# An expert-FFN encoder kernel whose last two experts, last sums and final norm are put in another order

## The chip, the cores and the metric

The kernel runs on one core of one Trainium2 chip. The metric is the device time of one execution in microseconds; a time quoted for a kernel is the median of its runs. The stretch that the profiler records (the span) is slightly shorter than that time.

## What is computed

One layer of an encoder over 256 frames of width 1024: a token mixer, a cross-attention into 256 memory tokens, and then a top-4-of-32 expert FFN, with a residual add after each, and an RMSNorm at the end. All arrays are float32. The part that this case is about is the expert FFN and the last norm; in the reference, with the blocks of sorted tokens written as what they amount to:

```
for e in range(32):                       # tok, g: the frames routed to e and their gates
    gu    = hn[tok] @ w_gate_up[e] + b_gate_up[e]          # 1024 -> 2048
    x_glu = minimum(gu[:, :1024], 7.0)
    x_lin = clip(gu[:, 1024:], -7.0, 7.0)
    act   = (x_lin + 1) * (x_glu * sigmoid(1.702 * x_glu))
    y     = act @ w_down[e] + b_down[e]                    # 1024 -> 1024
    acc   = acc.at[tok].add(y * g[:, None])
out = rmsnorm(h + acc, g_final)           # x * rsqrt(mean(x * x) + 1e-5) * gain
```

Each expert's weights are 12 MB, so the FFN alone reads 384 MB.

## The kernel before

The front (mixer, attention, router) takes the first part of the run and is not touched. Then the kernel walks through the experts 0 to 31. An expert has six weight chunks of 2 MB: c0 to c3 are quarters of `w_gate_up`, c4 and c5 halves of `w_down` (`expert_source`, L288). Chunk number n = 6·expert + c runs from 0 to 191 and goes into slot n mod 11 of a ring of 11 slots in SBUF. SyncE (SP) alone issues these loads, in the order of n, each as soon as chunk n − 11 has been used (L372 to L375; the semaphore `chunks_used` counts chunks that TensorE has finished). The gain of the last norm, `gfin` (512 KB, the same row for each partition), is issued behind the last chunk, when its place in the ring is free (L376).

For an expert s, up to 64 frames are gathered into the rows of a tile, and TensorE (PE) works in this order, written out by hand for all 32 experts (L808 to L821):

- `gate_up(s)` (L739): a bias matmul, then 16 matmuls for each of c0 to c3 into PSUM banks 0 and 1. Between c0 and c1 comes `scatter(s-1)` (L793): eight matmuls that spread the former expert's output over the frames, the first half of the frames into banks 4 and 5, the second into banks 2 and 3.
- `gather(s+1)` (L724), `turn_gates(s)` (L761), `bias_down(s)` (L775, bank 3), `turn_act(s)` (L768, the activated tile transposed), `turn_tokens(s+1)` (L733).
- `down(s)` (L781): 16 matmuls for each of c4 and c5 into bank 3.

VectorE (DVE) prepares the next expert's selection, computes the activation in four steps (`activate`, L1357 to L1366; the sigmoid between them is ScalarE's, L1011), scales the next expert's frames (L1353) and adds the scattered rows to `acc` (`add_back`, L1368, two additions of 128x1024, one for each half of the frames). ScalarE (ACT) copies PSUM tiles to SBUF through one helper at L843: the gathered frames, the gates, the transposed activation (`act_out`) and the output (`y_out`, which waits for both down chunks). ACT and DVE do the experts in hardware loops. The helper `more_rounds` (L304) stands behind them on each engine: a branch at L308 over a block for experts with more than 64 frames, which this input does not have.

The end, after the last expert: `scatter(31)`, the two additions, on DVE the branch of `more_rounds`, on ACT for each half of the frames a sum of squares (L854) and a root (L1049), on DVE a Newton step of four small instructions for 1/root (L1066 to L1069) and two multiplications by rstd and `gfin` (L1427), for one half of the frames after the other. SP stores each of the four results of 128x512 when it is ready (L388).

The order of the end on TensorE and on VectorE, in the code:

```python
                down(s, ring_chunk)                 # L820, s = 31 at last
            scatter(E - 1)                          # L821
...
            for c in range(TC):                     # L1421, DVE
                dve.wait_ge(end_squares, c + 1)
                dve.wait_ge(end_root, c + 1)
                newton(end_linked, 5, c)
                for half in range(2):
                    dve.scalar_tensor_tensor(out=out_rows[:, c, part], in0=acc[:, c, part], ...)
```

Of the kernel before, what the change touches and what calls it, by code (L numbers as in the profile page):

```python
# [27 lines left out]
P = 128  # L28
# [64 lines left out]
def program(nc, x, mem, g_mix, w_in, w_pool, pool_scale, conv_w, w_out, g_xattn, g_mem, w_q, w_k,  # L93
            w_v, w_o, g_moe, w_router, b_router, w_gate_up, b_gate_up, w_down, b_down, g_final, out):
    with ExitStack() as ctx:
# [47 lines left out]
        sel = at("sel", 173, [P, TC, CAP])  # L143
        selg = [at(f"selg{i}", 173.5 + i, [P, TC, 2, CAP]) for i in range(2)]
# [38 lines left out]
        bank_xg, bank_y = 2, 3  # L183

# [40 lines left out]
        end_root, end_out = sem("end_root"), sem("end_out")  # L225
# [70 lines left out]
        GFIN_AFTER = max(n for n in range(TOTAL) if n % RING == RING - 2)  # L296
        gfin = at("gfin", {9: 176}[SLOT_ORDER[RING - 2]], [P, D])
# [6 lines left out]
        def more_rounds(eng, most, body):  # L304
# [3 lines left out]
            with eng.If(most > CAP):  # L308
                for b in range(1, ROUNDS):
# [9 lines left out]
        def _(sp):  # L319
# [52 lines left out]
            for n in range(RING, TOTAL):  # L372
# [11 lines left out]
            for c in range(TC):  # L384
                for half in range(2):
                    part = slice(half * HALF, (half + 1) * HALF)
                    sp.wait_ge(end_out, 2 * c + half + 1)
# [63 lines left out]
        def _(pe):  # L451
# [323 lines left out]
            def bias_down(par):  # L775
                for half in range(2):
                    pe.matmul(ps[CAP * half:CAP * (half + 1), bank_y, :], onehot[par][:],
# [3 lines left out]
            def down(s, wait_chunk):  # L781
                pe.wait_ge(aT_ok, s + 1)
                for h in range(DOWN):
                    w = wait_chunk(GATE_UP + h)
                    for r in range(4):
                        lhsT = actT[:, r * P + CAP * h:r * P + CAP * (h + 1)]
                        for half in range(2):
                            mm = pe.matmul(ps[CAP * half:CAP * (half + 1), bank_y, :], lhsT,  # L788
                                           w[:, r * D + half * HALF:r * D + (half + 1) * HALF], start=False,
                                           stop=(h == DOWN - 1 and r == 3), skip_group_check=True)  # L790
                    mm.then_inc(chunks_used, 1)

            def scatter(s):  # L793

                pe.wait_ge(y_ok, s + 1)
                for t in range(TC):
                    for half in range(2):
                        rws = slice(CAP * half, CAP * (half + 1))
                        mm = pe.matmul(ps[:, (4 if t == 0 else 2) + half, :], g_sb[rws, t * P:(t + 1) * P],  # L799
                                       y_sb[rws, :], start=True, stop=True, skip_group_check=True)  # L800
                    mm.then_inc(sc_full, 1)
# [6 lines left out]
            for s in range(E):  # L808
                def ring_chunk(c, s=s):
                    return expert_chunk(pe, s * PER_EXPERT + c)  # L810
# [3 lines left out]
                gate_up(s, s % 2, ring_chunk, between=scatter_last)  # L814
# [5 lines left out]
                down(s, ring_chunk)  # L820
            scatter(E - 1)  # L821

            def again(b, e, k):
                s = k + E
                def ring_chunk(c):
                    pe.wait_ge(big_full[c], k * 16 + 16 * (len(range(c, TOTAL, RING)) + 1))
# [10 lines left out]
            more_rounds(pe, most, again)  # L837
# [3 lines left out]
        def _(act_e):  # L841
# [167 lines left out]
            def sigmoid(s):  # L1009
                act_e.wait_ge(glu_ok, s + 1)  # L1010
                act_e.activation(sig[:], glu[:], ACT.Sigmoid, scale=ALPHA).then_inc(sig_ok, 1)  # L1011

            def gates_out(s):
                act_e.wait_ge(gT_full, s + 1)
                copy(g_sb[:], ps[:, bank_t[1], 0:SEQ], g_ok)

            def act_out(s):
                act_e.wait_ge(aT_full, s + 1)
                copy(actT[:], ps[:, bank_t[1], :], aT_ok)

            def y_out(s):
                act_e.wait_ge(chunks_used, s * PER_EXPERT + PER_EXPERT)
                copy(y_sb[:], ps[:, bank_y, :], y_ok)
# [4 lines left out]
            with act_e.Fori(0, E) as s:  # L1028
# [4 lines left out]
                y_out(s)  # L1033

            def again(b, e, k):
# [5 lines left out]
                y_out(s)  # L1041
            k = more_rounds(act_e, most, again)

            fetch_table(ACT.Sqrt)
            for c in range(TC):
# [3 lines left out]
                act_e.activation(stat[:, 4, 1, c:c + 1], stat[:, 4, 0, c:c + 1], ACT.Sqrt, bias=eps[:]).then_inc(end_root, 1)  # L1049


        @block.vector
        def _(dve):
# [303 lines left out]
            def activate(s):  # L1357
                dve.wait_ge(chunks_used, s * PER_EXPERT + GATE_UP)
# [7 lines left out]
                dve.tensor_tensor(act[:], lin[:], sig[:], ALU.mult).then_inc(act_ok, 1)  # L1366

            def add_back(s, before=acc):  # L1368
                for t in range(TC):
                    b = 4 if t == 0 else 2  # L1370
# [16 lines left out]
            def prepare_and_activate(s, par):  # L1387
                select(s + 1, s + 1, par)
                normalise_selected(s + 1)
                weigh(s + 1, s + 1, par)  # L1390
                activate(s)
                tokens_out(s + 1, par)
            prepare_and_activate(0, 1)
            add_back(0, before=h_rows)
            prepare_and_activate(1, 0)
            with dve.Fori(1, E // 2) as turn:
                e0 = turn * 2
                for u in range(2):
                    add_back(e0 + (u - 1))
                    prepare_and_activate(e0 + u, (u + 1) % 2)  # L1400
            add_back(E - 1)

            def again(b, e, k):
# [5 lines left out]
                activate(s)  # L1409
                add_back(s)  # L1410
            k = more_rounds(dve, most, again)
# [7 lines left out]
            dve.wait_ge(gfin_in, 16)  # L1419
# [30 lines left out]
```

## Time and profile before

| | us |
|---|---|
| median of 3 runs | 1128.85 (1128.48 to 1129.29) |
| the profiled execution | 1128.38 |
| its span | 1126.6 |
| mean granted share of TensorE's clock | 0.998 |

The profiled execution lasts 1.8 us longer than its span, and is 0.5 us shorter than the median. In the profile, times inside the span count from its start. TensorE is busy for 95% of the span, VectorE for 30%, ScalarE for 17%; the DMA engines are busy for 93.5% of it with the data queue alone. A busy share is no proof of what sets the end: the views to read are the waits of TensorE for a chunk, the rate of the DMA queue, and the chain of waits at the end.

### The profile page before, as it was taken

To read this page: it belongs to the slowest core of one execution; us is meant where nothing else is said; L and a number is where in the kernel's file an instruction comes from. 1 tells how busy PE (TensorE), PEld (TensorE's weight loads), DVE (VectorE), ACT (ScalarE), POOL (GpSimd) and SP (SyncE) were. 2 spreads that over 40 slices of the span, in tenths; PEclk is the share of its full clock that TensorE was granted. 3 is DMA by queue.
4 is the path that set the end of the run, shared out by engine and by line. 5 is a ranking of instruction groups with operands and counts; after the bars stand their busy time and mean duration, and the time that the engine had idled before them with its cause. 6 is when DMAs were issued, how large, how long until landed. Compare 5 with 4: busy or idle time off the path is not lost.

```text
span 1126.6 us, 12882 instructions
## 1 busy us (share of the span) xinstructions
PE 1071.1 (95%) x5420; PEld 486.9 (43%) x5421; DVE 341.2 (30%) x606; ACT 193.1 (17%) x322; POOL 24.9 (2%) x57
## 2 busy tenths in 40 slices
PE   8999999999999999999999999999999999999995
PEld 6898998533333333333333333333333323333332
DVE  5566654322222222222222222222222221122223
ACT  6533543201111011000000000000000000000002
POOL 6200000000000000000000000000000000000000
PEclk9999999999999999999999999999999999999999
DMA  9966548799999999999999999999999999999994
GB/s 351 356 219 208 177 183 347 288 429 426 428 427 429 428 428 427 428 428 428 427 427 428 427 429 427 428 428 429 427 428 427 427 427 428 428 429 427 427 427 163
DMA packets 52151, 437.94 MB, mean 389 GB/s; under 512 B 5328, under 2 KB 23168, under 8 KB 27520
## 3 DMA queue, kind: packets, MB, share of 16 engines
q1 hardware_dynamic: 52000, 437.10, 93.5%
q8 instruction: 45, 0.74, 0.3%
q14 instruction: 10, 0.08, 0.0%
q10 hardware_dynamic: 96, 0.02, 0.0%
HBM read 435.47 MB, written 1.05 MB: 387 GB/s over the span
## 4 chain that ended last, share of the span: by engine, by line
PE 62%; DMA 25%; DVE 9%; ACT 2%; issue 1%; DVEq 0%; POOL 0%; POOLq 0%; ACTq 0%
PE ps L754 27%; DMA slot<-in_w_gate_up 25%; PE ps L788 15%; PE ps L495 6%; PE ps L552 5%; PE ps L799 3%; PE ps L772 2%; DVE lin L1363 2%; DVE glu L1366 2%; DVE glu L1359 2%; DVE lin L1360 1%; ACT sig L843 1%; PE ps L518 1%; PE ps L743 1%; PE ps L472 1%
## 5 line engine op out<-in xcount | busy, mean ns | idle before, releaser
L754 PE MATMUL ps<-slot,xT 128*64 128x512 f32 x2048 | 456.9, 595 | 17.1 <-DMA slot<-in_w_gate_up 16.2
L754 PEld LDWEIGHTS ps<-slot,xT 128*64 128x64 f32 x2048 | 142.0, 136 | 310.3 <-issue 266.4
L788 PE MATMUL ps<-slot,sig 128*64 128x512 f32 x1024 | 226.8, 595 | 6.5 <-ACT sig L843 6.5
L1372 DVE TENSOR_TENSOR n_rows<-ps,n_rows 128x1024 f32<-128x1024 f32 x62 | 73.0, 1220 | 355.5 <-PE ps L799 355.5
L788 PEld LDWEIGHTS ps<-slot,sig 128*64 128x64 f32 x1024 | 70.7, 137 | 140.6 <-issue 127.9
L1011 ACT ACTIVATE sig<-glu 128x512 f32<-128x512 f32 x32 | 20.2, 630 | 546.2 <-DVE glu L1359 546.2
L1359 DVE TENSOR_SCALAR glu<-ps 128x512 f32<-128x512 f32 x32 | 22.1, 692 | 275.9 <-PE ps L754 275.9
L1109 DVE TENSOR_TENSOR w_lo<-ring,w_hi 128x1024 fp32r<-128x1024 f32 x56 | 68.5, 1232 | 62.5 <-ACT w_hi L843 61.4
L843 ACT ACTIVATE xg_sb<-ps 128x512 f32<-128x512 f32 x65 | 38.8, 597 | 243.2 <-PE ps L788 230.0
L843 ACT ACTIVATE w_hi<-ring 128x1024 fp32r<-128x1024 f32 x56 | 58.6, 1060 | 59.2 <-PE ps L495 32.1
L799 PE MATMUL ps<-xg_sb,g_sb 64*128 64x512 f32 x256 | 63.6, 615 | 0.7 <-ACT xg_sb L843 0.7
L728 PE MATMUL ps<-h_rows,sel_rstd 128*64 128x512 f32 x264 | 62.3, 592 | 0.6 <-DVE sel_rstd L1340 0.6
L799 PEld LDWEIGHTS ps<-xg_sb,g_sb 64*128 64x128 f32 x256 | 22.0, 186 | 41.8 <-issue 40.2
L772 PE MATMUL ps<-ident,glu 128*128 128x128 f32 x128 | 23.9, 310 | 13.8 <-DVE glu L1366 13.8
L1353 DVE TENSOR_TENSOR xT<-ps,gain_moe 128x512 f32<-128x512 f32 x33 | 22.8, 692 | 44.2 <-PE ps L736 44.2
L728 PEld LDWEIGHTS ps<-h_rows,sel_rstd 128*64 128x64 f32 x264 | 18.9, 137 | 37.8 <-issue 37.1
L772 PEld LDWEIGHTS ps<-ident,glu 128*128 128x128 f32 x128 | 17.9, 209 | 23.3 <-DVE glu L1366 23.3
L843 ACT ACTIVATE sig<-ps 128x512 f32<-128x512 f32 x32 | 19.1, 597 | 32.1 <-PE ps L772 32.1
L495 PE MATMUL ps<-hn_hi,w_hi 128*128 128x256 f32 x160 | 23.2, 288 | 0.0
L1363 DVE SCALAR_TENSOR_TENSOR lin<-lin,glu 128x512 f32<-128x512 f32 x32 | 22.1, 692 | 1.2
L1366 DVE TENSOR_TENSOR glu<-lin,sig 128x512 f32<-128x512 f32 x32 | 22.1, 692 | 1.1
L495 PE MATMUL ps<-hn_lo,w_hi 128*128 128x256 f32 x160 | 22.5, 283 | 0.0
(194 smaller groups left out, 701.2 us busy)
## 6 DMA issues: line engine op xcount, KB each, us to landing
slot<-in_w_gate_up SPq DMA_DIRECT2D x128, 2048.0 KB, 36.3
slot<-in_w_down SPq DMA_DIRECT2D x64, 2048.0 KB, 37.3
ring<-in_w_in SPq DMA_DIRECT2D x8, 1024.0 KB, 13.1
ring<-in_w_out SPq DMA_DIRECT2D x4, 1024.0 KB, 11.9
ring<-in_w_k SPq DMA_DIRECT2D x4, 1024.0 KB, 5.5
ring<-in_w_q SPq DMA_DIRECT2D x4, 1024.0 KB, 5.8
ring<-in_w_o SPq DMA_DIRECT2D x4, 1024.0 KB, 5.0
ring<-in_w_v SPq DMA_DIRECT2D x3, 1024.0 KB, 11.9
```

The lines of the kernel that those rows point to most:

```text
L495: mm = pe.matmul(bank[:, (j % 2) * SEQ:(j % 2 + 1) * SEQ], w[:, k, :], src[:, k, :], start=(n == 0 and k == 0), stop=(n == 2 and k == KC - 1),
L552: mm = pe.matmul(ps[:, bank_row[r], :], src[:, k, t * P:(t + 1) * P], w[:, half * HALF:(half + 1) * HALF], start=(n == 0 and k == 0), stop ...
L728: mm = pe.matmul(ps[CAP * half:CAP * (half + 1), bank_xg, :], sel_rstd[:, t, :], h_rows[:, t, half * HALF:(half + 1) * HALF], start=(t == ...
L754: mm = pe.matmul(ps[CAP * half:CAP * (half + 1), bank, :], lhsT, w[:, a * CHUNK + bank * D + half * HALF:a * CHUNK + bank * D + (half + 1) ...
L772: mm = pe.transpose(ps[:, bank_t[1], j * P:(j + 1) * P], act[:].rearrange("s (p r) -> s r p", r=4)[:, j, :], ident[:])
L788: mm = pe.matmul(ps[CAP * half:CAP * (half + 1), bank_y, :], lhsT, w[:, r * D + half * HALF:r * D + (half + 1) * HALF], start=False, stop= ...
L799: mm = pe.matmul(ps[:, (4 if t == 0 else 2) + half, :], g_sb[rws, t * P:(t + 1) * P], y_sb[rws, :], start=True, stop=True, skip_group_chec ...
L843: act_e.activation(dst, src, ACT.Copy).then_inc(done, 1)
L1109: dve.tensor_tensor(w_lo[j % LO_BUFS][:].rearrange("p (k n) -> p k n", **shape), src, w_hi[j % HI_BUFS][:].rearrange("p (k n) -> p k n", * ...
L1359: dve.tensor_scalar(glu[:], ps[:, 0, :], LIMIT, None, ALU.min).then_inc(glu_ok, 1)
L1363: dve.scalar_tensor_tensor(out=lin[:], in0=lin[:], scalar=1.0, in1=glu[:], op0=ALU.add, op1=ALU.mult).then_inc(step_link, 1)
L1372: dve.tensor_tensor(acc[:, t, :].rearrange("p (a n) -> p a n", a=2), ps[:, b:b + 2, :], before[:, t, :].rearrange("p (a n) -> p a n", a=2) ...
```

## The change

- **Order of the last chunks.** The last eight chunk numbers are given out anew: 184 to 187 are expert 31's c0 to c3, 188 and 189 expert 30's c4 and c5, 190 and 191 expert 31's c4 and c5. TensorE does expert 31's gate/up directly after expert 30's activation has been turned, then expert 30's down, with the turn of expert 31's activation between its two halves, then expert 31's down.
- **Buffers.** Expert 31's sigmoid, transposed activation, gates and output get tiles of their own, in ring slots that are free by then, and its down sums in bank 2.
- **The last chunk** comes as four loads of 512 KB with a semaphore each (4 KB per partition, where the chunk has 16 KB), and TensorE waits for each quarter ahead of its four matmuls.
- **Scatters.** Expert 30's and 31's scatters are summed in PSUM: banks 4 and 5 for the first half of the frames, 0 and 1 for the second. Expert 30's first part runs between the two downs, its second part after expert 31's down. One `add_back` serves both.
- **Branch and `gfin`.** DVE waits for `gfin` and takes the branch of `more_rounds` ahead of the last additions, which now stand in the blocks of two branches (L308's block and one for the other case). `gfin` moves to another place in the ring.
- **Norm.** DVE computes `acc_gained` = first half's `acc` times `gfin` after both additions, then both Newton steps; ACT multiplies `acc_gained` by rstd in two pieces (first half of the frames), and DVE does the second half as before.

The diff, cut to its core (names of semaphores, arguments handed through and the block for more rounds are left out):

```diff
+sig_last, g_last = at("sig_last", 112, [P, HALF]), at("g_last", 114, [P, SEQ])
+y_last, acc_gained = at("y_last", 115, [P, HALF]), at("acc_gained", 12, [P, D])
...
+bank_y_last = 2
...
+def chunk_at(n):
+    e, c = n // PER_EXPERT, n % PER_EXPERT
+    if n >= TOTAL - 8 and n < TOTAL - 4:
+        return E - 1, n - (TOTAL - 8)
+    if n >= TOTAL - 4 and n < TOTAL - 2:
+        return E - 2, GATE_UP + n - (TOTAL - 4)
+    return e, c
+place_of = {chunk_at(n): n for n in range(TOTAL)}
+gate_up_used = {e: place_of[e, GATE_UP - 1] + 1 for e in range(E - 2, E)}
+down_used = {e: place_of[e, PER_EXPERT - 1] + 1 for e in range(E - 2, E)}
+GFIN_AFTER = max(n for n in range(TOTAL) if n % RING == 6)
+gfin = at("gfin", 8, [P, D])
+assert SLOT_ORDER[6] == 0 and SLOT_ORDER[(TOTAL - 9) % RING] == 7 and GFIN_AFTER < TOTAL - 8
+tail_in = [sem(f"tail_in{r}") for r in range(4)]
...
+    for n in range(RING, TOTAL - 1):
         sp.wait_ge(chunks_used, n - RING + 1)
-        sp.dma_start(slots[SLOT_ORDER[n % RING]][:], expert_source(n // PER_EXPERT, n % PER_EXPERT)) \
-            .then_inc(big_full[n % RING], 16)
+        sp.dma_start(slots[SLOT_ORDER[n % RING]][:], expert_source(*chunk_at(n))).then_inc(big_full[n % RING], 16)
+    sp.wait_ge(chunks_used, TOTAL - RING)
+    last = w_down[0, bass.ds(E - 1, 1), HALF:2 * HALF, :].rearrange("o (p r) n -> p (o r) n", r=4)
+    for r in range(4):
+        sp.dma_start(slots[SLOT_ORDER[(TOTAL - 1) % RING]][:, D * r:D * (r + 1)], last[:, r, :]).then_inc(tail_in[r], 16)
...
+    def down(s, wait_chunk, last=False, between=None):
         pe.wait_ge(aT_ok, s + 1)
+        act_rows, bank = (sig_last, bank_y_last) if last else (actT, bank_y)
         for h in range(DOWN):
-            w = wait_chunk(GATE_UP + h)
+            w = slots[SLOT_ORDER[(TOTAL - 1) % RING]] if last and h == DOWN - 1 else wait_chunk(GATE_UP + h)
             for r in range(4):
-                lhsT = actT[:, r * P + CAP * h:r * P + CAP * (h + 1)]
+                if last and h == DOWN - 1:
+                    pe.wait_ge(tail_in[r], 16)
+                lhsT = act_rows[:, r * P + CAP * h:r * P + CAP * (h + 1)]
                 for half in range(2):
-                    mm = pe.matmul(ps[CAP * half:CAP * (half + 1), bank_y, :], lhsT,
+                    mm = pe.matmul(ps[CAP * half:CAP * (half + 1), bank, :], lhsT,
                                    w[:, r * D + half * HALF:r * D + (half + 1) * HALF], start=False,
                                    stop=(h == DOWN - 1 and r == 3), skip_group_check=True)
             mm.then_inc(chunks_used, 1)
+            if between is not None and h == 0:
+                between()
+    def scatter_part(s, t, bank, y, gates, first=True, last=True):
+        pe.wait_ge(y_ok, s + 1)
+        for half in range(2):
+            rws = slice(CAP * half, CAP * (half + 1))
+            mm = pe.matmul(ps[:, bank + half, :], gates[rws, t * P:(t + 1) * P], y[rws, :], start=first, stop=last,
+                           skip_group_check=True)
+        mm.then_inc(sc_full, 1)
...
+    for s in range(E - 1):
         def scatter_last(s=s):
             if s > 0:
                 scatter(s - 1)
-        gate_up(s, s % 2, ring_chunk, between=scatter_last)
+        gate_up(s, s % 2, ring_chunk(s), between=scatter_last)
         gather(s + 1)
         turn_gates(s, s % 2)
         bias_down(s % 2)
         turn_act(s)
         turn_tokens(s + 1)
-        down(s, ring_chunk)
-    scatter(E - 1)
+        if s < E - 2:
+            down(s, ring_chunk(s))
+    gate_up(E - 1, (E - 1) % 2, ring_chunk(E - 1))
+    pe.wait_ge(aT_ok, E - 1)
+    turn_gates(E - 1, (E - 1) % 2)
+    bias_down((E - 1) % 2, bank_y_last)
+    down(E - 2, ring_chunk(E - 2), between=lambda: turn_act(E - 1))
+    scatter_part(E - 2, 0, 4, y_sb, g_sb, last=False)
+    down(E - 1, ring_chunk(E - 1), last=True)
+    scatter_part(E - 2, 1, 0, y_sb, g_sb, last=False)
+    scatter_part(E - 1, 0, 4, y_last, g_last, first=False)
+    scatter_part(E - 1, 1, 0, y_last, g_last, first=False)
...
+    with act_e.Fori(0, E - 2) as s:
         sigmoid(s)
         tokens_out(s + 1)
         gates_out(s)
         act_out(s)
-        y_out(s)
+        y_out(s, s * PER_EXPERT + PER_EXPERT)
+    sigmoid(E - 2)
+    tokens_out(E - 1)
+    gates_out(E - 2)
+    act_out(E - 2)
+    sigmoid(E - 1, last=True)
+    gates_out(E - 1, last=True)
+    act_out(E - 1, last=True)
+    y_out(E - 2, down_used[E - 2])
+    y_out(E - 1, down_used[E - 1], last=True)
...
+    act_e.wait_ge(end_rstd, 1)
+    for half in range(2):
+        part = slice(half * HALF, (half + 1) * HALF)
+        act_e.activation(out_rows[:, 0, part], acc_gained[:, part], ACT.Copy,
+                         scale=stat[:, 4, 2, 0:1]).then_inc(end_out[0], 1)
...
+    with dve.Fori(1, E // 2 - 1) as turn:
         e0 = turn * 2
         for u in range(2):
             add_back(e0 + (u - 1))
-            prepare_and_activate(e0 + u, (u + 1) % 2)
-    add_back(E - 1)
+            prepare_and_activate(e0 + u, (u + 1) % 2, (e0 + u) * PER_EXPERT + GATE_UP)
+    add_back(E - 3)
+    prepare_and_activate(E - 2, 1, gate_up_used[E - 2])
+    activate(E - 1, gate_up_used[E - 1], last=True)
+    def add_last():
+        dve.sem_inc(sc_added, TC)
+        add_back(E - 1, second=0)
...
+    dve.wait_ge(gfin_in, 16)
+    def last_and_dummy():
+        add_last()
+        prepare(E, 0)
+        tokens_out(E, 0)
+    more_rounds(dve, most, again, last_and_dummy)
+    with dve.If(most < CAP + 1):
+        add_last()
...
-    dve.wait_ge(gfin_in, 16)
-    dve.wait_ge(sc_added, k * TC + E * TC)
+    dve.tensor_tensor(acc_gained[:], acc[:, 0, :], gfin[:], ALU.mult).then_inc(end_link, 1)
+    ends[0] += 1
+    dve.wait_ge(end_link, ends[0])
     for c in range(TC):
         dve.wait_ge(end_squares, c + 1)
         dve.wait_ge(end_root, c + 1)
         newton(end_linked, 5, c)
-        for half in range(2):
-            part = slice(half * HALF, (half + 1) * HALF)
-            dve.scalar_tensor_tensor(out=out_rows[:, c, part], in0=acc[:, c, part],
-                                     scalar=stat[:, 4, 2, c:c + 1], in1=gfin[:, part], op0=ALU.mult,
-                                     op1=ALU.mult).then_inc(end_out, 1)
+        if c == 0:
+            dve.sem_inc(end_rstd, 1)
+    for half in range(2):
+        part = slice(half * HALF, (half + 1) * HALF)
+        dve.scalar_tensor_tensor(out=out_rows[:, 1, part], in0=acc[:, 1, part], scalar=stat[:, 4, 2, 1:2],
+                                 in1=gfin[:, part], op0=ALU.mult, op1=ALU.mult).then_inc(end_out[1], 1)
```

## Rows read from the trace of the kernel before

**Rows 1.** Busy time, clock and DMA by stretch: the last experts, then 1109 to 1110.

```profile
core 0: us, PE busy (x) PEld busy (x) DVE busy (x) ACT busy (x) POOL busy (x), PEclk, DMA share, GB/s
...
1050.00:1100.00 50.00, 46.73 (x218) 15.49 (x216) 10.12 (x19) 3.29 (x6) 0.00 (x0) 1.00 1.01 428
...
1109.00:1110.00 1.00, 1.00 (x8) 0.35 (x6) 0.00 (x0) 0.00 (x0) 0.00 (x0) 1.00 0.36 147
```

**Rows 2.** Timeline, TensorE: c3 of experts 30 and 31 starts when it lands.

```profile
1070.28 3.65 PE L754 MATMUL ps<-slot,xT 128*64 128x512 f32 x16 [1.25 <-DMA slot<-in_w_gate_up]
...
1099.65 3.65 PE L754 MATMUL ps<-slot,xT 128*64 128x512 f32 x16 [1.24 <-DMA slot<-in_w_gate_up]
```

**Rows 3.** Timeline, SP: issue of chunk 191, of gfin and of the four stores.

```profile
1059.88 4.24 SPq L374 DMA_DIRECT2D slot<-in_w_down  x1
...
1085.34 0.33 SPq L377 DMA_DIRECT2D gfin<-in_g_final  x1
1121.45 3.10 SPq L388 DMA_DIRECT2D out_h<-h_rows  x4
```

**Rows 4.** DMA issues of chunk 191, of gfin, of the four stores: time to landing.

```profile
issues: line engine op xcount, KB each, median us to landing
slot<-in_w_down SPq DMA_DIRECT2D x1, 2048.0 KB, 49.5
...
gfin<-in_g_final SPq DMA_DIRECT2D x1, 512.0 KB, 25.2
...
out_h<-h_rows SPq DMA_DIRECT2D x4, 256.0 KB, 2.1
```

**Rows 5.** Chain of waits, from chunk 189's matmuls on: start us, us, what.

```profile
1103.35 0.69 DVE glu L1359
...
1106.15 0.76 PE ps L772 x4
...
1107.59 7.11 PE ps L788 x32
...
1114.72 0.61 ACT xg_sb L843
...
1115.37 1.15 PE ps L799 x4
...
1116.55 2.37 DVE n_rows L1372 x2
...
1119.07 0.54 issue
...
1119.89 0.17 DVE stat L1066
```

**Rows 6.** Timeline, expert 31: frames (DVE); c0, scatter(30), c1, gates, bias (TensorE).

```profile
1078.04 0.69 DVE L1353 TENSOR_TENSOR xT<-ps,gain_moe 128x512 f32<-128x512 f32 x1 [1.32 <-PE ps L736]
...
1085.56 3.60 PE L754 MATMUL ps<-slot,xT 128*64 128x512 f32 x16
...
1089.10 1.99 PE L799 MATMUL ps<-xg_sb,g_sb 64*128 64x512 f32 x8
...
1091.02 7.40 PE L754 MATMUL ps<-slot,xT 128*64 128x512 f32 x32
...
1104.95 0.44 PE L764 MATMUL ps<-ident,selg 128*128 128x128 f32 x2
...
1105.32 0.41 PE L777 MATMUL ps<-bias,onehot 96*64 96x512 bf16 x2
```

**Rows 7.** ScalarE's copy with a scale for each partition: duration ns min/median/max.

```profile
L930 ACT ACTIVATE v_rows<-ps,stat x4: 670/683/691, 37.2 to 39.0; 128x512 f32<-128x512 f32 x4
```

**Rows 8.** Timeline of the end: table load and squares (ACT), last multiplications (DVE).

```profile
1115.33 1.28 ACT L848 ACT_TABLE_LOAD   x1
...
1117.80 1.06 ACT L854 ACTIVATE h_squares<-n_rows 128x1024 f32<-128x1024 f32 x1 [0.97 <-DVE n_rows L1372]
...
1119.19 1.04 ACT L854 ACTIVATE h_squares<-n_rows 128x1024 f32<-128x1024 f32 x1
...
1120.67 1.41 DVE L1427 SCALAR_TENSOR_TENSOR h_rows<-n_rows,stat,gfin 128x512 f32<-128x512 f32 x2
...
1122.77 1.41 DVE L1427 SCALAR_TENSOR_TENSOR h_rows<-n_rows,stat,gfin 128x512 f32<-128x512 f32 x2
```

**Rows 9.** Busy time by stretch (columns as in Rows 1): while the stores move.

```profile
1125.00:1125.50 0.50, 0.00 (x0) 0.00 (x0) 0.00 (x0) 0.00 (x0) 0.00 (x0) 0.50 1.03 385
```

**Rows 10.** Busy time by stretch (columns as in Rows 1): the front's loads of 4 KB rows.

```profile
5.00:10.00 5.00, 3.56 (x25) 3.12 (x24) 2.48 (x5) 3.54 (x9) 4.27 (x12) 1.00 1.03 415
```

More of the change, by code:

```diff
@@ L302, in load_most, with more_rounds @@
             return eng.value_load(most_i[0:1, 0:1], min_val=0, max_val=SEQ)
-        def more_rounds(eng, most, body):
+        def more_rounds(eng, most, body, first=lambda: None):
             k_reg = eng.alloc_register(f"rounds_{eng.engine.name}")
@@ L308, in more_rounds @@
             with eng.If(most > CAP):
+                first()
                 for b in range(1, ROUNDS):
@@ L791, in down @@
                     mm.then_inc(chunks_used, 1)
-            def scatter(s):
-                pe.wait_ge(y_ok, s + 1)
-                for t in range(TC):
-                    for half in range(2):
[L798 to L801, printed above, removed]
+                    if between is not None and h == 0:
[7 more added lines that the diff above has]
+                mm.then_inc(sc_full, 1)
+            def scatter(s):
+                scatter_part(s, 0, 4, y_sb, g_sb), scatter_part(s, 1, 2, y_sb, g_sb)
             gather(0)
@@ L835, in again, with dummy @@
                 scatter(s)
-            more_rounds(pe, most, again)
+            def dummy():
+                gather(E)
+                turn_tokens(E)
+            more_rounds(pe, most, again, dummy)
         @block.scalar
@@ L1007, in tokens_out, with sigmoid, gates_out, act_out @@
                 copy(xg_sb[:], ps[:, bank_xg, :], xg_ok)
-            def sigmoid(s):
+            def sigmoid(s, last=False):
                 act_e.wait_ge(glu_ok, s + 1)
-                act_e.activation(sig[:], glu[:], ACT.Sigmoid, scale=ALPHA).then_inc(sig_ok, 1)
-            def gates_out(s):
+                act_e.activation((sig_last if last else sig)[:], glu[:], ACT.Sigmoid, scale=ALPHA).then_inc(sig_ok, 1)
+            def gates_out(s, last=False):
                 act_e.wait_ge(gT_full, s + 1)
-                copy(g_sb[:], ps[:, bank_t[1], 0:SEQ], g_ok)
-            def act_out(s):
+                copy((g_last if last else g_sb)[:], ps[:, bank_t[1], 0:SEQ], g_ok)
+            def act_out(s, last=False):
                 act_e.wait_ge(aT_full, s + 1)
[L1019 to L1023, printed above, removed]
+                copy((sig_last if last else actT)[:], ps[:, bank_t[1], :], aT_ok)
+            def y_out(s, used, last=False):
+                act_e.wait_ge(chunks_used, used)
+                if last:
+                    copy(y_last[:], ps[:, bank_y_last, :], y_ok)
+                else:
+                    copy(y_sb[:], ps[:, bank_y, :], y_ok)
             fetch_table(ACT.Sigmoid)
@@ L1365, in activate, with add_back @@
                 dve.wait_ge(sig_ok, s + 1)
-                dve.tensor_tensor(act[:], lin[:], sig[:], ALU.mult).then_inc(act_ok, 1)
-            def add_back(s, before=acc):
+                dve.tensor_tensor(act[:], lin[:], (sig_last if last else sig)[:], ALU.mult).then_inc(act_ok, 1)
+            def add_back(s, before=acc, second=2):
                 for t in range(TC):
-                    b = 4 if t == 0 else 2
+                    b = 4 if t == 0 else second
                     dve.wait_ge(sc_full, s * TC + t + 1)
```

49 lines of the change are left out of this document (21 added, 28 removed).

## The prediction

> **What bounds the kernel now.** First the stretches of busy time [rows 1]: through the last experts the DMA engines are busy all the time and move 428 GB/s, while TensorE (PE) has idle gaps. Then TensorE's timeline [rows 2]: c3 of expert 30 and of expert 31 start when they land, 29.37 us apart. That is six chunks, so a 2 MB chunk lands every 4.9 us, and the loads set the pace up to c3 of the last expert, chunk 189, there at 1099.61. Then the landings [rows 3, 4]: chunk 191 is issued at 1059.88 and lands 49.5 us later, at 1109.4, which the cadence gives too; `gfin` at 1085.34 + 25.2 = 1110.5. The DMA queue is drained at about 1110, and the span ends at 1126.6. Last the chain of waits [rows 5]: from 1099.65 on no load ends a wait. TensorE finishes c3, stands still from 1103.3 to 1106.15 for the activation, turns it, waits for its copy, and does both down chunks from 1107.59 to 1114.70, though c4 was there at about 1104.5. Copy, scatter, additions, branch, norm and stores follow in a row. So the end is a chain of latencies of 27 us behind chunk 189; what shortens it counts in full.
>
> **The loads.** Chunk n is issued when chunk n − 11 has been used. Chunk 191 needs chunk 180, c0 of expert 30, and up to there the order of use is the old one, so I keep the landings: 187 at 1089.8, 188 at 1094.7, 189 at 1099.6, 190 at 1104.5. SP issues five loads where two stood (four quarters and `gfin`), at 0.33 us each when the queue has room [rows 3], with some 25 us of backlog ahead of them. What a quarter costs at landing, no row shows directly. Nearest is `gfin`, also 512 KB in 4 KB pieces: it lands 1.1 us behind chunk 191 [rows 3, 4], which is its bytes at 428 GB/s (1.2 us) with nothing on top. Loads of 4 KB rows in the front run at 415 GB/s [rows 10], 3% under the 428. Farthest is the lone store: 2.1 us for 256 KB [rows 4], of which 0.68 us are data at 385 GB/s [rows 9], so 1.4 us on top if nothing overlapped. I take 1.25 us per quarter, nothing added: the last lands at 1109.5, `gfin` at 1110.7; the other end is rival A. The Trainium skill ("DMA: Bandwidth & Descriptors", Anatomy of one DMA) gives each transfer a fixed 2.0 us besides bytes at 436 GB/s, which speaks against cutting a load into four; by it a quarter would take 3.2 us and the sum would end on the slower side (an estimate of 1133). The landing of `gfin` does not bear that out for loads that queue behind each other.
>
> **TensorE until chunk 189.** Expert 31's frames are scaled at 1078.04 + 0.69 = 1078.7 [rows 6], before as after. Its gate/up now starts there, 3.54 us a chunk (1085.56 to 1089.10), and catches up with the loads: c3, chunk 187, runs from 1089.8 to 1093.5. Turn of the gates and bias, 0.44 and 0.41 [rows 6], end at 1094.4, before chunk 188. The activation takes 2.8 us (1103.35 to 1106.15 [rows 5]), so it is there at 1096.3, beside expert 30's first down half (1094.75 to 1098.4). The turn between the halves, 0.76 [rows 5], ends at 1099.2, and its copy on ACT is hidden by the second half. So TensorE meets chunk 189 at 1099.65 as before, with a margin of 0.4 us; were it used up, the excess would go straight into the end.
>
> **From chunk 189 to the last down matmul.** Before 1099.65 to 1114.70. After: second half of down(30), 3.68, to 1103.33, as c3 did ahead of DVE's start at 1103.35 [rows 2, 5]; copy 0.61 with gaps of 0.06; half a scatter, (1091.02 − 1089.10)/2 = 0.96 [rows 6], to 1104.96 (chunk 190 has landed); down(31) 7.11 [rows 5], to 1112.07. **Gain 2.6.** The quarters don't bind: the fourth is wanted only at about 1111.0. Four waits of TensorE cost between nothing and 0.04 each, the gap behind a release in the chain; I take nothing, since they are over before they are reached. Behind them in TensorE's queue stand only the scatters.
>
> **Scatter and additions.** The copy of expert 31's output is done at 1112.74; beside it TensorE does expert 30's second scatter part until about 1112.97, so 0.2 us of it stick out. The first part of expert 31's scatter takes 1.15, the additions start at 1114.15 instead of 1116.55. **Gain 2.4.** The additions, 2.37, end at 1116.52. One `add_back` fewer lies off the path. The wait for `gfin` and the branch now stand ahead of the additions: 1110.7 and 0.97 (1118.92, where the additions' 2.37 ended, to 1119.89 [rows 5]) give 1111.7, with 2.4 us in hand. ACT's table load of 1.28 [rows 8] starts at 1112.7 and is over before the first square.
>
> **Norm.** The path loses the branch, 0.97, and gets `acc_gained`, a multiplication of 128x1024. No row shows it from SBUF; an addition of that size is 1.2 (half of 2.37), two multiplications of half the size 1.41 [rows 8], ACT's square 1.06. I take 1.2, the same operation with another operator, with 1.06 and 1.41 as ends. The end of the second branch's block costs between nothing, if it falls through, and 0.54, the stall behind the branch taken at 1119.07 [rows 5]; I take nothing, as no jump is needed there. The first Newton step, 0.75 (1119.89 to 1120.64, where the multiplications begin [rows 5, 8]), then ends at 1118.6 with its gaps, instead of 1120.64. **Gain 2.05.** Square and root take 1.39 a half (1117.80 to 1119.19 [rows 8]), so ACT has both halves by about 1118.2.
>
> **Split and stores.** ACT multiplies the first half in two pieces; a copy with a scale takes 0.68 [rows 7], one without 0.61. The first store is issued at 1119.35 (before 1121.45: gain 2.1). DVE does the second Newton step and the last multiplications, 0.77 + 1.41, until 1120.83, where it was 1124.2 before. By DVE's last piece the last store would land at 1120.86 + 2.1 = 1122.95. But four stores are now ready within 1.5 us, and at 0.68 us each [rows 9] the queue needs 2.1 + 3 × 0.68 = 4.1 us from the first issue: 1123.5. This later one sets the end. Before, the last issue began at 1121.45 + 3.10 − 0.34 = 1124.2, landed at 1126.3, and the span ended 0.3 later. After: 1123.5 + 0.3 = **1123.8, gain 2.8**. The split frees more of DVE than the store queue can pass on.
>
> **Sum.** 1128.38 − 2.8 = 1125.6 for an execution like the profiled one. That one lies 0.5 under the median, so the forecast against the median of 1128.85 is **1126.0**. Ends: all costs at their dear end (0.21 for `acc_gained`, 0.54 for the block's end, 0.16 for the waits) leave a gain of 1.9; at the cheap end (0.14, 0.07 for the copy, 0.2 for stores at 428 GB/s, 0.2 for the scatter wholly hidden) 3.4. So this case runs from 1125.4 to 1127.0. A change of 0.2%, 2.26 us, is about what a measurement can tell from none: faster means under 1126.6.
>
> **Rivals.**
> - *A, slower: the quarters and `gfin` pay a fixed cost each.* With d us on top of 1.22 per load, `gfin` lands at 1104.5 + 5 × (1.22 + d), and DVE waits for it ahead of the branch and the additions. From d = 0.5 that delays the additions; from d = 1.1 the kernel is slower than before, from d = 1.5 by over 0.2%. With the store's 1.4 us: `gfin` at 1117.6, additions at 1118.6, 4.4 later than in the sum, so 1.6 slower, 1130.5. Against it: `gfin` itself [rows 3, 4] and the front [rows 10]. 5%, of which 3% slower by over 0.2%.
> - *B: branches give part of it back.* If the block's end stalls as the branch did, 0.54, on the way to `acc_gained`, and one more price is dear, the gain is 2 or less: about 1126.9. For it: the stall is there at the one jump in the chain [rows 5]. Against: it was a taken jump over a block. 13%, no measurable change.
> - *C: TensorE is late at chunk 189.* The margin is 0.4 us. If the activation or the turn slips by 1.2, the end slips by 0.8, to 1126.8. Against: the activation has 2.1 us to spare before the turn. 4%.
> - *D: cheaper than its rows.* Stores overlap better than 0.68 apiece, and DVE's last piece sets the end: gain 3.4 or more, 1125.3. 8%.
>
> **How the numbers follow.** The forecast has 70%: 65% under 1126.6, 5% above, where dear ends meet. With D, 73% faster. B, C, the forecast's 5% and A's 2% make 24% for no measurable change; 3% slower. The range from 1125.2 to 1127.2 takes in the forecast's own, B, most of C and half of D, and leaves out A.
>
> **What would show it.** Right: the PE timeline starts down(30)'s second half at 1099.65 and ends down(31) near 1112.1 with no wait for a quarter; the additions start near 1114.1; DVE goes into `acc_gained` without a gap; the first store is issued near 1119.4 and DMA is busy without a pause until the last. Wrong: TensorE waiting for a quarter, `gfin` behind 1113, a stall of some 0.5 between the additions and `acc_gained`, another rate of loads ahead of 1099, or the last store landing before the queue's 4.1 us.

## The result and the profile after

The changed kernel takes 1126.40 us (median of 10 runs, 1125.69 to 1127.50) against 1128.77 for the kernel before in the same rounds: ratio 0.9978, 95% interval 0.9970 to 0.9986. A second measurement gave 1126.37 against 1128.90, 0.9976 (0.9966 to 0.9986). The forecast was 1126.0, the range 1125.2 to 1127.2. Of the twelve executions of one version below (`acc_gained` on GpSimd), two took 1130.48 and 1138.63 us, which widens its interval and raises its ratio.

Below is the chain of waits of the changed kernel (start us, us, what) from chunk 189's matmuls on, the counterpart of [rows 5].

```profile
1100.30 3.68 PE ps L812 x16
...
1104.01 0.61 ACT xg_sb L884
...
1104.65 1.13 PE ps L824 x4
1105.78 7.02 PE ps L812 x32
1112.80 1.94 PE ps L824 x8
...
1114.77 2.37 DVE n_rows L1430 x2
...
1117.16 0.05 DVEq L1485
1117.21 0.16 issue
1117.37 1.24 DVE acc_gained L1494
...
1118.63 0.17 DVE stat L1124
...
1120.38 0.75 DVE h_rows L1505
```

The activation and its turn are gone from the chain: TensorE does expert 30's second down half (1100.30), waits for one copy (1104.01), does a scatter part (1104.65) and goes into down(31) at 1105.78. From there to the first addition it has no gap: the scatters stand at 1112.80, the additions at 1114.77. Behind the additions, 0.05 and 0.16 are what the end of the branch's block costs, where the taken branch had cost 0.54 and its neighbours 0.4 more; then comes `acc_gained`, 1.24, which is new on the path.

The loads: SP's issues (first fence, timeline) and the time from issue to landing (second fence) of the last two quarters and of `gfin`, counterparts of [rows 3] and [rows 4].

```profile
1069.12 4.24 SPq L396 DMA_DIRECT2D slot<-in_w_down  x1
...
1073.40 4.25 SPq L396 DMA_DIRECT2D slot<-in_w_down  x1
...
1077.69 0.43 SPq L398 DMA_DIRECT2D gfin<-in_g_final  x1
1120.21 1.96 SPq L409 DMA_DIRECT2D out_h<-h_rows  x4
```

```profile
slot<-in_w_down SPq DMA_DIRECT2D x1, 512.0 KB, 39.8
...
slot<-in_w_down SPq DMA_DIRECT2D x1, 512.0 KB, 36.8
...
gfin<-in_g_final SPq DMA_DIRECT2D x1, 512.0 KB, 33.7
```

The third quarter lands at 1069.12 + 39.8 = 1108.9, the fourth at 1073.40 + 36.8 = 1110.2, `gfin` at 1077.69 + 33.7 = 1111.4: each 1.2 to 1.3 behind the one ahead of it. That is what 512 KB take at 428 GB/s, but the DMA engines together move only half of that here (busy time by stretch, columns as in [rows 1]):

```profile
1050.00:1100.00 50.00, 46.69 (x220) 15.86 (x216) 9.44 (x17) 3.74 (x8) 0.00 (x0) 1.00 1.00 426
1108.00:1109.00 1.00, 1.00 (x8) 0.34 (x6) 0.00 (x0) 0.00 (x0) 0.00 (x0) 1.00 0.53 217
```

At a busy share of 0.53 they move 217 GB/s, so for its busy time an engine still moves about what it moved before (217/0.53 = 409, against 426). This fits engines of which some are through and the others go on at their pace; the views give the mean of all engines only, so it is argued, not shown. TensorE wants the fourth quarter at about 1111.9, 1.7 after it has landed, and the chain shows no wait for it.

The four stores are issued from 1120.21 to 1122.2, in 2 us instead of 3.1. While they move (busy time by stretch, columns as in [rows 1]) the DMA engines have no pause:

```profile
1122.50:1123.00 0.50, 0.00 (x0) 0.00 (x0) 0.00 (x0) 0.00 (x0) 0.00 (x0) 0.50 1.03 389
```

Each profiled execution starts its last stage at another moment, so the measure for the experiments is a **stretch** that leaves the front out: from the first matmul on chunk 189 (before, c3 of expert 31; after, c5 of expert 30) to the end of the span. Before, it is 1126.6 − 1099.65 = 26.95; after, 1124.7 − 1100.30 = 24.4. The gain of the stage is thus 2.55. The spans differ by 1.9 only, because chunk 189 landed 0.65 later in this execution; the last section comes back to that.

### The profile page after: what moved, and what is told of

The parts are those of the page before. It is cut to its first block, busy times and chain, and to the rows that moved or that the text cites. A ratio compares the mean times of both kernels' runs of the same rounds, so it can differ in the third digit from the quotient of the medians.

```text
span 1124.7 us, 12831 instructions
## 1 busy us (share of the span) xinstructions
PE 1069.5 (95%) x5408; PEld 486.3 (43%) x5409; DVE 337.2 (30%) x597; ACT 193.8 (17%) x323; POOL 24.3 (2%) x57
## 4 chain that ended last, share of the span: by engine, by line
PE 62%; DMA 25%; DVE 9%; ACT 2%; issue 1%; DVEq 0%; POOL 0%; POOLq 0%; ACTq 0%
PE ps L775 26%; DMA slot<-in_w_gate_up 21%; PE ps L812 15%; PE ps L516 6%; PE ps L573 5%; DMA slot<-in_w_down 4%; PE ps L824 4%; PE ps L793 2%; DVE lin L1421 2%; DVE glu L1424 2%; DVE glu L1417 2%; DVE lin L1418 1%; ACT sig L884 1%; PE ps L539 1%; PE ps L764 1%
## 5 line engine op out<-in xcount | busy, mean ns | idle before, releaser
L812 PE MATMUL ps<-slot,sig 128*64 128x512 f32 x992 | 219.9, 595 | 7.3 <-ACT sig L884 6.2
L1430 DVE TENSOR_TENSOR n_rows<-ps,n_rows 128x1024 f32<-128x1024 f32 x60 | 70.7, 1219 | 352.7 <-PE ps L824 352.7
L516 PE MATMUL ps<-hn_hi,w_lo 128*128 128x256 f32 x160 | 22.5, 283 | 0.0
```

Of the source, the lines that this page charges most:

```text
L516: mm = pe.matmul(bank[:, (j % 2) * SEQ:(j % 2 + 1) * SEQ], w[:, k, :], src[:, k, :], start=(n == 0 and k == 0), stop=(n == 2 and k == KC - 1),
L812: mm = pe.matmul(ps[CAP * half:CAP * (half + 1), bank, :], lhsT, w[:, r * D + half * HALF:r * D + (half + 1) * HALF], start=False, stop=(h ...
L1430: dve.tensor_tensor(acc[:, t, :].rearrange("p (a n) -> p a n", a=2), ps[:, b:b + 2, :], before[:, t, :].rearrange("p (a n) -> p a n", a=2) ...
```

## The experiments

All times are medians; "before" is the kernel before in the same rounds. Stretches are worked out as above, each from one profile. The diffs are cut: waits, semaphores and lines that stand in another diff are left out.

| kernel | stretch, us | time, us | before, us | ratio (95% interval) |
|---|---|---|---|---|
| before | 26.95 | | | |
| branch ahead only | 26.5 | 1128.45 | 1128.83 | 0.9996 (0.9987 to 1.0005) |
| branch ahead and split norm only | 27.5 | 1129.38 | 1128.83 | 1.0005 (0.9996 to 1.0014) |
| new order only | 24.6 | 1126.39 | 1129.00 | 0.9978 (0.9969 to 0.9986) |
| changed, no split norm | 24.0 | 1126.05 | 1128.83 | 0.9976 (0.9967 to 0.9985) |
| changed | 24.4 | 1126.37 | 1128.90 | 0.9976 (0.9966 to 0.9986) |
| changed, last chunk in one load | 25.9 | 1127.98 | 1128.83 | 0.9994 (0.9985 to 1.0003) |
| changed, turn behind the down | 25.6 | 1127.37 | 1128.90 | 0.9984 (0.9974 to 0.9993) |
| the same, copies swapped | 24.4 | 1126.34 | 1128.90 | 0.9976 (0.9965 to 0.9987) |
| changed, `acc_gained` on GpSimd | 24.0 | 1126.06 | 1129.00 | 0.9987 (0.9967 to 1.0008) |
| filled gaps, no split norm | 23.3 | 1125.31 | 1129.00 | 0.9966 (0.9953 to 0.9979) |
| filled gaps, `acc_gained` on GpSimd | 23.3 | 1124.74 | 1129.00 | 0.9965 (0.9952 to 0.9978) |
| filled gaps, half of it on GpSimd | 22.8 | 1124.75 | 1128.90 | 0.9962 (0.9947 to 0.9976) |

The times alone hardly tell neighbours apart (the intervals are 0.17% wide or more); the stretches do.

**The parts alone.** The new order, with the norm on VectorE alone and the additions where they were in the kernel before:

```diff
-dve.wait_ge(gfin_in, 16)
-more_rounds(dve, most, again, last_and_dummy)
-with dve.If(most < CAP + 1):
-    add_last()
+add_last()
+k = more_rounds(dve, most, again, dummy)
+dve.wait_ge(gfin_in, 16)
+dve.wait_ge(sc_added, k * TC + E * TC)
```

> The changed kernel with only its new order on TensorE, its loads and its summed scatters: the branch and the wait for gfin stand behind the last additions again, and the norm is VectorE's alone. Theory (the order carries the gain): additions 14.5 us into the stretch from chunk 189's first matmul, as in the changed kernel, and from there the 10.1 us of the kernel before: 24.6 (changed kernel 24.4, before 27.0). Rival (the gain is shared with the end of VectorE): 25.4 or more.

Measured 24.6: the additions start 14.5 into the stretch, as expected, and the rest is the old 10.1. So the new order, with the quarters and the summed scatters that belong to it here, carries 2.4 of the 2.55 us. What the quarters bring of it is measured below; the summed scatters were not run alone.

The branch on the kernel before, alone and with the split:

```diff
+dve.wait_ge(gfin_in, 16)
+more_rounds(dve, most, again, lambda: add_back(E - 1))
+with dve.If(most < CAP + 1):
+    add_back(E - 1)
-add_back(E - 1)
-k = more_rounds(dve, most, again)
-dve.wait_ge(gfin_in, 16)
-dve.wait_ge(sc_added, k * TC + E * TC)
```

> The kernel before with only the wait for gfin and the branch moved ahead of the last additions. Theory: the Newton step then waits for ScalarE's first root instead of the branch, 0.55 us earlier: stretch 26.4 (before 26.95), so this alone is as good as or better than branch and split together. Rival: the branch's end behind the block stalls by 0.5 again, and the stretch stays at 26.9.

> The kernel before with only the end of VectorE changed: the wait for gfin and the branch ahead of the last additions, and the norm split over two engines. Theory: the branch gives 0.97, less the 0.25 of the second block, acc_gained takes 1.24 back, the split gains little because the stores queue: stretch 26.5 (before 26.95). Rival: branch and split gain their full 0.97 and 1.4 less acc_gained, 25.8.

Alone it gives 0.5 (26.5), as the theory had it. With the split the stretch is 27.5, half a us longer than before, where even the theory had expected a small gain (a possible reason for part of it comes below, with the last chunk in one load). And the changed kernel without the split:

```diff
-dve.tensor_tensor(acc_gained[:], acc[:, 0, :], gfin[:], ALU.mult).then_inc(end_link, 1)
...
     newton(end_linked, 5, c)
+    for half in range(2):
+        dve.scalar_tensor_tensor(out=out_rows[:, c, part], in0=acc[:, c, part], scalar=stat[:, 4, 2, c:c + 1],
+                                 in1=gfin[:, part], op0=ALU.mult, op1=ALU.mult).then_inc(end_out[c], 1)
...
-act_e.activation(out_rows[:, 0, part], acc_gained[:, part], ACT.Copy, scale=stat[:, 4, 2, 0:1])
```

> The changed kernel with the norm on VectorE alone, as before: no acc_gained, Newton step and two multiplications for one half of the frames, then for the other. Theory: acc_gained lies on the path of all four stores, and what the split saves on VectorE is lost again because the four stores queue. Without it the first Newton step starts when ScalarE's root is there, 1.1 us earlier, the last multiplication ends 4.3 us later, and the last store has no queue ahead of it: the stretch from chunk 189's first matmul shrinks from 24.4 to about 24.05. Rival (the split is worth the two multiplications it takes from VectorE): the stretch grows by 0.5 to 1.4, to 24.9 or more.

Measured 24.0, shorter than with the split. Its timeline of the end:

```profile
1116.78 0.29 ACT L1102 ACTIVATE stat<-stat,eps 128x1 f32<-128x1 f32 x1
...
1117.18 0.16 DVE L1119 RECIPROCAL stat<-stat 128x1 f32<-128x1 f32 x1 [0.48 <-ACT stat L1102]
...
1118.74 3.10 SPq L409 DMA_DIRECT2D out_h<-h_rows  x4
...
1120.07 1.41 DVE L1495 SCALAR_TENSOR_TENSOR h_rows<-n_rows,stat,gfin 128x512 f32<-128x512 f32 x2
```

The Newton step (1117.18) waits for ScalarE's root (1116.78 + 0.29) and for nothing else. The stores go out over 3.1 us from 1118.74, and the last is issued at 1121.5, 21.6 into the stretch; with the split it is issued at 1121.8, 21.5 into it. So the split brings the last issue forward by only 0.1: `acc_gained` moves the first store back by 1.0 us, and then the fourth stands in the queue behind three others. The slowest of the four stores takes 2.5 from issue to landing, without the split 2.1. **The split is a loss of 0.4 us in the changed kernel.**

**The last chunk in one load.**

```diff
-for r in range(4):
-    sp.dma_start(slots[SLOT_ORDER[(TOTAL - 1) % RING]][:, D * r:D * (r + 1)], last[:, r, :]).then_inc(tail_in[r], 16)
+sp.dma_start(slots[SLOT_ORDER[(TOTAL - 1) % RING]][:], expert_source(E - 1, PER_EXPERT - 1)).then_inc(tail_in[0], 16)
```

> The changed kernel with its last chunk in one load of 2 MB again, everything else as changed. Measured by the stretch from the first matmul on chunk 189 to the end of the span, which is 26.95 us before and 24.4 us after the change. Theory: the quarters let TensorE begin on what has landed; in one piece chunk 191 lands 4.9 us behind chunk 190, 9.7 us into the stretch, while TensorE wants it at 8.85, so TensorE waits 0.9 us and the end comes 0.9 later: 25.3. Rival: each quarter pays a cost of its own, so one load lands earlier and the stretch stays at 24.4 or gets shorter.

Chain of waits of this kernel:

```profile
1061.27 49.48 DMA slot<-in_w_down
1110.75 0.04 issue
1110.80 3.65 PE ps L810 x16
```

TensorE now starts on chunk 191 when it has landed, 9.8 into the stretch (chunk 189's first matmul is at 1101.04), and the additions come 0.9 later than in the changed kernel. That is the theory. The quarters cost nothing and bring 0.9. The stretch grew by 1.5, 0.6 more than that. The rows of the DMA queues while the stores move (packets, MB, share of 16 engines; then KB each and us to landing) hold a hint:

```profile
q1 hardware_dynamic: 576, 1.05, 47.1%
q14 instruction: 1, 0.01, 0.3%
...
out_h<-h_rows SPq DMA_DIRECT2D x4, 256.0 KB, 2.5
```

One 8 KB packet of queue 14, an instruction load, falls among the stores. The profile of the branch with the split has one there as well, and misses its expectation by 1.0; that of the changed kernel has none there. In both, the stores' end drags on for 0.4 to 0.6 at a busy share of about 0.06, which is one DMA engine of sixteen. The profile of the branch alone has such a packet too, but where its queue pauses between the second and the third store, and its stretch is as expected. That the instruction load is the cause is argued, not shown: no run moved it alone.

**The turn between the halves.** Moved behind expert 30's down, once as it is, and once with ScalarE's two copies swapped (the second part of the diff):

```diff
-down(E - 2, ring_chunk(E - 2), between=lambda: turn_act(E - 1))
+down(E - 2, ring_chunk(E - 2))
+turn_act(E - 1)
...
-act_out(E - 1, last=True)
 y_out(E - 2, down_used[E - 2])
+act_out(E - 1, last=True)
```

> The changed kernel with expert 31's activation turned behind expert 30's down instead of between its halves. Theory: the turn then runs on the path, and its copy stands ahead of the copy of expert 30's output in ScalarE's queue, so the scatter part behind it waits for two copies: 0.75 + 0.6, less what TensorE's wait for the one copy covers now: stretch 24.4 + 1.2 = 25.6. Rival: the wait covers it, 24.4.

> As the one with the turn behind expert 30's down, but ScalarE copies expert 30's output first. Theory: the turn now fills TensorE's wait for that copy, the scatter part covers the second copy, and chunk 190 is there in time: stretch 24.4 as in the changed kernel, so the place of the turn matters only through ScalarE's queue. Rival (the turn between the halves is worth its own 0.75): 25.2.

25.6 and 24.4, as expected. The chain of the first, then the timeline of the second:

```profile
1104.58 0.69 PE ps L793 x4
...
1105.30 0.60 ACT sig_last L885
1105.89 0.50 ACT xg_sb L885
...
1106.44 1.13 PE ps L824 x4
```

```profile
1103.39 0.75 PE L793 MATMUL ps<-ident,glu 128*128 128x128 f32 x4
1103.51 0.60 ACT L885 ACTIVATE xg_sb<-ps 128x512 f32<-128x512 f32 x1 [8.15 <-PE ps L812]
...
1104.16 1.13 PE L824 MATMUL ps<-xg_sb,g_sb 64*128 64x512 f32 x4
1104.17 0.60 ACT L885 ACTIVATE sig_last<-ps 128x512 f32<-128x512 f32 x1
```

In the first, the copy of expert 30's output (1105.89) stands in ScalarE's queue behind the copy of the turned activation (1105.30). In the second it goes first, beside the turn, and the turn fills a gap that TensorE has anyway. The place of the turn is free; the order of two copies on ScalarE is worth 1.2 us.

**Versions beyond the change.** The wait for the copy is a gap of TensorE's of 0.67. With chunk 190 in quarters too, and the scatter part between the halves of down(31) (here without the split norm):

```diff
-scatter_part(E - 2, 0, 4, y_sb, g_sb, last=False)
-down(E - 1, ring_chunk(E - 1), last=True)
+down(E - 1, ring_chunk(E - 1), last=True, between=lambda: scatter_part(E - 2, 0, 4, y_sb, g_sb, last=False))
...
-w = slots[SLOT_ORDER[(TOTAL - 1) % RING]] if last and h == DOWN - 1 else wait_chunk(GATE_UP + h)
+w = slots[SLOT_ORDER[(TOTAL - 2 + h) % RING]] if last else wait_chunk(GATE_UP + h)
```

> The changed kernel without the split of the norm, with chunk 190 in quarters too and expert 30's first scatter part between the two halves of expert 31's down instead of ahead of it. Theory: TensorE's wait for the copy of expert 30's output and for chunk 190 goes, since the first quarters have landed, and the scatter part fills no gap any more: down(31) starts 3.5 us into the stretch instead of 5.4 and ends at 11.6 instead of 12.5. Stretch 24.07 less 0.95, 23.1. Rival: TensorE catches up with the loads and waits for the quarters of chunk 191, so at most 0.3 is gained.

Timeline of its TensorE:

```profile
1101.31 3.65 PE L813 MATMUL ps<-slot,sig 128*64 128x512 f32 x16 [0.51 <-DMA slot<-in_w_down]
1104.79 3.60 PE L813 MATMUL ps<-slot,sig_last 128*64 128x512 f32 x16
1108.32 1.13 PE L825 MATMUL ps<-xg_sb,g_sb 64*128 64x512 f32 x4
1109.38 3.65 PE L813 MATMUL ps<-slot,sig_last 128*64 128x512 f32 x16
```

Down(31) starts 3.5 into the stretch, as expected, without a gap, and the additions come 0.8 earlier. Stretch 23.3 (expected 23.1).

`acc_gained` at the end of GpSimd's program instead of on VectorE, alone and with the filled gaps:

```diff
+pool.wait_ge(gfin_in, 16)
+k = more_rounds(pool, most, lambda b, e, k: None)
+pool.wait_ge(sc_added, k * TC + (E * TC - TC + 1))
+for half in range(2):
+    pool.tensor_tensor(acc_gained[:, part], acc[:, 0, part], gfin[:, part], ALU.mult).then_inc(gained, 1)
```

> The changed kernel with acc_gained on GpSimd instead of VectorE, in two halves behind the first addition, beside VectorE's second addition. Theory (acc_gained on VectorE's path is what makes the split a loss): the first Newton step starts with ScalarE's first root, 17.3 us into the stretch instead of 18.3, the first store is issued at 18.9 instead of 19.9, and the stretch is 23.4 instead of 24.4. Rival: the four stores or GpSimd's multiplication (the nearest row has 1.65 us for 768 elements) hold it up, and it stays at 24 or more.

> Both together: quarters for chunk 190, expert 30's first scatter part between the halves of expert 31's down, acc_gained on GpSimd. Theory: the two gains lie behind each other on the path and add up: 22.4 us of stretch, and a time some 4.5 us below the kernel before. Rival: gfin, which lands about 11.2 us into the stretch, and the branch behind it hold up the additions, so that less than half of the first gain shows.

24.0 and 23.3 instead of 23.4 and 22.4: of the 1.0 that GpSimd was to bring, about 0.6 does not come in the first, and the second lacks 0.9 in all (its filled gaps, too, bring 0.8 instead of 0.95). The timeline of the first shows where the 0.6 goes:

```profile
1116.22 2.50 POOL L475 TENSOR_TENSOR acc_gained<-n_rows,gfin 128x512 f32<-128x512 f32 x2 [1072.55 <-DVE n_rows L1439]
...
1117.75 0.16 DVE L1133 RECIPROCAL stat<-stat 128x1 f32<-128x1 f32 x1 [0.48 <-ACT stat L1110]
1117.95 0.79 DVE L1134 SCALAR_TENSOR_TENSOR stat<-stat 128x1 f32<-128x1 f32 x1
...
1118.77 0.16 DVE L1135 SCALAR_TENSOR_TENSOR stat<-stat 128x1 f32<-128x1 f32 x1
```

GpSimd multiplies from 1116.22 to 1118.72. VectorE's reciprocal (1117.75) runs through beside it, but the next Newton instruction, on 128x1, takes 0.79 instead of 0.16 and ends when GpSimd does. The version with both shows the same 0.79. The Trainium skill ("SBUF — State Buffer", "SBUF: two separate sides") says that VectorE and GpSimd share one pair of SBUF ports as an exclusive lock, which a VectorE instruction with two SBUF inputs also needs against a GpSimd instruction that reads SBUF. The trace agrees: the reciprocal has one input, the held instruction two. To test it, with one multiplication on GpSimd and the other piece on VectorE:

```diff
+pool.tensor_tensor(acc_gained[:, HALF:], acc[:, 0, HALF:], gfin[:, HALF:], ALU.mult).then_inc(gained, 1)
...
+dve.scalar_tensor_tensor(out=out_rows[:, 0, 0:HALF], in0=acc[:, 0, 0:HALF], scalar=stat[:, 4, 2, 0:1],
+                         in1=gfin[:, 0:HALF], op0=ALU.mult, op1=ALU.mult).then_inc(end_out[0], 1)
...
+act_e.activation(out_rows[:, 0, HALF:], acc_gained[:, HALF:], ACT.Copy, scale=stat[:, 4, 2, 0:1])
```

> Chunk 190 in quarters, expert 30's first scatter part between the halves of expert 31's down, and of the first half of the frames one piece on VectorE, as before, and one on ScalarE, whose acc_gained is made by GpSimd in one multiplication. Theory: with all of acc_gained on GpSimd VectorE's second Newton instruction was held for 0.79 us until GpSimd's second multiplication ended; with one multiplication, over before the Newton step, no hold: stretch 22.75 (23.23 with both). Rival: the hold has another cause or the stores queue, and it stays at 23.2 or more.

```profile
1115.24 1.27 POOL L477 TENSOR_TENSOR acc_gained<-n_rows,gfin 128x512 f32<-128x512 f32 x1 [1071.61 <-DVE n_rows L1438]
...
1116.77 0.16 DVE L1132 RECIPROCAL stat<-stat 128x1 f32<-128x1 f32 x1 [0.48 <-ACT stat L1111]
1116.97 0.16 DVE L1133 SCALAR_TENSOR_TENSOR stat<-stat 128x1 f32<-128x1 f32 x1
...
1119.13 1.41 DVE L1512 SCALAR_TENSOR_TENSOR h_rows<-n_rows,stat,gfin 128x512 f32<-128x512 f32 x2
```

GpSimd is done at 1116.51, ahead of the Newton step, and the second instruction (1116.97) takes 0.16. The stretch is 22.8 as expected, 4.2 under the kernel before and 1.6 under the changed one. By time it is 1124.75, 0.38% under the kernel before, and not to be told from the other filled version with GpSimd (1124.74).

And the changed kernel again:

> The changed kernel itself, beside the others on one chip: stretch 24.4, time 0.2% under the kernel before. What differs from the first profiled execution is where chunk 189 lands, by some tenths of a us.

24.4, with the additions 14.5 into the stretch both times: the stage repeats to within a tenth, and only its start moves.

## Why the prediction came out as it did

- **The loads.** The landings came as forecast: quarters 1.25 apart, `gfin` 1.2 behind the last, 1.7 us in hand at the fourth quarter. Rival A fell: the single load is slower. The reason given for the 1.25 does not hold as it stands: the prediction takes `gfin`'s 1.1 us in the kernel before for its bytes at 428 GB/s, but from 1109 to 1110 all engines together moved 147 GB/s [rows 1]. What the rows support is the spacing itself, not that rate. The Trainium skill ("DMA: Bandwidth & Descriptors", Anatomy of one DMA) has a fixed 2.0 us for a DMA on GpSimd's path, most of it the wait for completion. For SyncE's loads that queue behind each other it does not add up: they land 1.25 apart, where an estimate that adds the page's 2.0 to each makes 3.2.
- **TensorE until chunk 189 and to the last down matmul.** Right: margin 0.4 (turn over at 1099.8, chunk at 1100.26), the last down matmul 12.5 into the stretch where 12.4 was forecast. Rival C did not happen.
- **Additions.** Forecast 14.5 into the stretch, measured 14.5. This is the 2.4 us. The agreement is in part luck: the scatter part ahead of down(31) took 1.13 instead of 0.96, and down(31) and what follows it were each 0.1 shorter than their terms.
- **Norm.** Two terms were sized too small. The end of the block, taken as nothing, cost 0.2: less than the 0.54 of rival B, but not free. ScalarE's copy took 0.71 instead of 0.68 and started 0.08 behind the Newton step. The first store went out 19.9 into the stretch instead of 19.7.
- **Split and stores.** The bound was the right one: four stores, 4.1 us from the first issue to the last landing, forecast and measured (1120.21 to 1124.3). Rival D (stores closer than 0.68 apart) did not happen. But the prediction only noted that the split frees more than the queue can pass on. It did not weigh it against leaving the norm where it was, and so missed that this part of the change is a loss: with the queue as the bound, what counts is when the first store goes out, and `acc_gained` delays that.
- **Sum.** The stage gained 2.55 where 2.8 was forecast; the measured time fell by 2.4 and 2.5. Of the 0.25 that are missing, 0.2 are there when the first store goes out: the block's end and the copy, in the main.

## What to carry to other kernels

At the end of a kernel that streams weights, what follows the last load counts in full: put the work that does not need it ahead of it, and cut the last load into pieces when the engine would otherwise wait for the whole. Where results leave through a queue that is the bound, hurry the first one out; dividing the work so that all are ready together gains nothing. Two engines that share a port don't share work for free: look at the duration of the smallest instruction beside the moved one.

## What was not expected of the hardware

The front decides when the last stage starts: over the profiled executions here, of all these kernels, chunk 189 landed between 1099.6 and 1101.3. In some of them TensorE's granted clock falls to its lower level (1.2 GHz) at about 203, after a stretch in which it was busy throughout. Busy time by stretch (columns as in [rows 1]) of the repeated run of the changed kernel, and then the second of these stretches in the kernel before, where the clock stays up although TensorE was just as busy from 200 to 202.5:

```profile
200.00:202.50 2.50, 2.50 (x26) 2.50 (x24) 0.61 (x4) 2.06 (x3) 0.00 (x0) 1.00 1.04 446
202.50:206.50 4.00, 4.00 (x24) 4.00 (x23) 1.53 (x12) 1.63 (x4) 0.00 (x0) 0.57 0.91 299
```

```profile
202.50:206.50 4.00, 3.55 (x31) 3.33 (x30) 2.28 (x16) 1.63 (x4) 0.00 (x0) 1.00 0.88 283
```

In the profiles with such a fall, the changed kernel's second one among them, chunk 189 landed at 1100.7 or later, in the others at 1100.4 or earlier. The change does not touch this part, and kernels with and without the change show both. Why the clock falls in one execution and not in the other is open.

The first profile of the changed kernel shows no such fall and still lands chunk 189 0.65 later than before. The router's matmuls (the first line is the kernel before, the second the changed one) put this into the front as well:

```profile
198.91 0.98 PE L700 MATMUL ps<-wr_sb,gT 128*128 128x32 f32 x8
```

```profile
199.51 0.98 PE L721 MATMUL ps<-wr_sb,gT 128*128 128x32 f32 x8
```

They already start 0.6 later, and expert 0's first gate/up matmul is 0.6 later too (211.63 against 211.04). So nearly all of the 0.65 is there before the part that the change touches, and the loads run at about the same rate after it (426 and 428 GB/s from 1050 to 1100). What delays the front in that execution is open.
